# Mirrored token groups, mask by matmul, unnormalised tokens and a ten-place gather ring in a mixer and expert kernel on eight cores

**Profiler page.** One profiled execution on the slowest core, in us unless ns is written; L12 is line 12 of the kernel. 1 busy time (PEld: TensorE's weight loads), 2 busy tenths in 40 slices (PEclk: granted clock), 3 DMA queues, 4 the chain that ended last, 5 costly groups with the idle time before them and its releaser, 6 DMA issues.

```text
span 390.9 us, 5650 instructions; the slowest of 8 cores (377.4 to 390.9 us)
## 1 busy us (share of the span) xinstructions
PE 221.0 (57%) x2288; PEld 140.8 (36%) x2288; DVE 188.5 (48%) x429; ACT 119.7 (31%) x292; POOL 106.4 (27%) x87
## 2 busy tenths in 40 slices
PE   0957992799899996764533823336524233333331
PEld 0947950389699794343201600004200000000000
DVE  1547989332262137532484476443287334443341
ACT  3657321212411223550414214211245211122114
POOL 1327803000100004020323422533414234525510
PEclk9996998698999999895555855556855555555555
DMA  7999888070799935997299799999798999999980
GB/s 181 303 321 342 287 239 293 0 216 2 218 291 311 342 135 177 287 341 274 86 299 324 266 306 318 333 338 324 231 307 299 296 319 341 329 342 330 341 307 13
DMA packets 21635, 103.69 MB, mean 265 GB/s; under 512 B 2628, under 2 KB 3780, under 8 KB 13416
## 3 DMA queue, kind: packets, MB, share of 16 engines
q0 software_dynamic: 9216, 67.11, 52.1%
q1 hardware_dynamic: 12392, 36.21, 29.7%
HBM read 103.05 MB, written 0.26 MB: 264 GB/s over the span
## 4 chain that ended last, share of the span: by engine, by line
DMA 40%; PE 29%; DVE 15%; ACT 7%; issue 5%; SPq 1%; POOL 1%; POOLq 0%; ACTq 0%; PEldq 0%; DVEq 0%
DMA rows<-in_w_experts,eidx 30%; PE ps L987 11%; DMA wb<-in_w_blocks 6%; DVE rows L925 5%; PE ps L1238 4%; PE ps L1205 3%; PE ps L1157 3%; DMA xr<-in_x_rows 2%; DMA xt_raw<-in_x_turned 2%; PE ps L1112 2%; PE ps L1063 2%; ACT diag L583 1%; ACT acts L578 1%; POOL rows L401 1%; PE ps L1180 1%
## 5 line engine op out<-in xcount | busy, mean ns | idle before, releaser
L1238 PE MATMUL ps<-rows,diag 128*32 128x256 f32 x512 | 64.9, 598 | 118.7 <-ACT diag L583 118.4
L401 POOL DMA_INDIRECT rows<-in_w_experts,eidx x64 | 78.8, 1232 | 190.7 <-PE ps L1238 142.8
L925 DVE SCALAR_TENSOR_TENSOR rows<-rows,hgd 128x1024 f32<-128x1024 f32 x64 | 78.3, 1226 | 104.0 <-DMA rows<-in_w_experts,eidx 103.9
L1238 PEld LDWEIGHTS ps<-rows,diag 128*32 128x32 f32 x512 | 13.3, 136 | 165.7 <-ACT diag L583 163.2
L578 ACT ACTIVATE acts<-dots,stat 128x1 f32<-128x1 f32 x64 | 18.9, 295 | 137.3 <-DVE rows L925 137.1
L987 PE MATMUL ps<-xt_h,wk_h 128*128 128x272 f32 x64 | 20.8, 325 | 17.1 <-DVE xt_l L653 16.8
L1205 PE MATMUL ps<-wb,hg_t 128*32 128x128 f32 x384 | 15.8, 321 | 10.1 <-DMA wb<-in_w_blocks 7.5
L583 ACT ACTIVATE diag<-gmask,acts 128x32 f32<-128x32 f32 x64 | 20.6, 321 | 2.1
L987 PEld LDWEIGHTS ps<-xt_h,wk_h 128*128 128x128 f32 x64 | 13.8, 215 | 18.0 <-POOL wk_l L372 17.4
L987 PE MATMUL ps<-xt_l,wk_h 128*128 128x272 f32 x64 | 20.1, 314 | 0.0
L987 PE MATMUL ps<-xt_h,wk_l 128*128 128x272 f32 x64 | 20.0, 312 | 0.0
(11 more groups left out here) (207 smaller groups left out, 411.9 us busy)
## 6 DMA issues: line engine op xcount, KB each, us to landing
wb<-in_w_blocks SPq DMA_DIRECT2D x48, 512.0 KB, 10.9
xt_raw<-in_x_turned SPq DMA_DIRECT2D x8, 272.0 KB, 6.9
wk_raw<-in_wk_chunks SPq DMA_DIRECT2D x8, 256.0 KB, 5.5
xr<-in_x_rows SPq DMA_DIRECT2D x4, 512.0 KB, 8.5
wx<-in_w_blocks SPq DMA_DIRECT2D x4, 512.0 KB, 19.4
rows<-in_w_experts,eidx POOLq DMA_INDIRECT x64, 9.1
rope<-in_rope SPq DMA_DIRECT2D x1, 544.0 KB, 8.4
decay<-in_decay SPq DMA_DIRECT2D x1, 288.0 KB
```

The source lines that it names most:

```text
L401: nc.gpsimd.indirect_dma_start(out=rows[:, n % GRING, :, :].rearrange("p a d -> p (a d)"), out_offset=None, in_=w_experts, in_offset=bass. ...
L925: nc.vector.scalar_tensor_tensor(rows[:, n % GRING, 0, :], rows[:, n % GRING, 0, :], 1.0, hgd[:, w, :], ALU.mult, ALU.mult, accum_out=dots ...
L1238: ins = nc.tensor.matmul(ps[tile32(a), w, 0:QUARTER], diag[:, n % DRING, :], rows[:, n % GRING, 1, a * QUARTER:(a + 1) * QUARTER], start=F ...
```

**Old kernel.**

- median of 3 runs: 390.87 us (390.39 to 394.43)
- span of the profiled execution, slowest core: 390.9 us (other cores from 377.4)
- busy PE, DVE, ACT, POOL: 221.0, 188.5, 119.7, 106.4 us
- DMA moved: 103.69 MB, mean 265 GB/s
- of these by the gathers (q0): 67.11 MB, 52.1% of 16 engines' span
- chain that ended last: DMA 40%, PE 29%, DVE 15%, ACT 7%, issue 5%

**Reference program.**

```python
def mixer_sublayer(h, ...):
    a = rmsnorm(h, norm_w)
    mq, mk, mv, mo, rq, rk, rv, rg, gates = split(a @ w_in)      # 4 + 4 heads of 128
    h_m = mlstm_heads(mq, mk, mv, i_pre, f_pre)                   # gates cumulated, weights exp(d - max), causal
    out_m = head_norm(sigmoid(mo) * h_m)
    ret = retention_heads(rotary(rq), rotary(rk), rv)             # causal, decays by position
    out_r = silu(rg) * head_norm(ret)
    return concat([out_m, out_r]) @ w_out

def peer_ffn(x, ...):                                             # for each token, 8 heads
    s = einsum(x @ w_query, sub_keys)                             # 2 sides of 128 keys
    top, eidx = top 16 of the sums of the two sides' top 16
    gate = softmax(top)
    act = gelu(sum(w_down[eidx] * x))
    return sum(gate * act * w_up[eidx])

h = h + mixer_sublayer(h, ...);  h = h + peer_ffn(rmsnorm(h), ...);  out = rmsnorm(h)
```

**Patch.** Core c takes the 32-token groups c and 15 - c rather than two neighbours. All cores use one fixed token order, so the first wave's window is slots 0 to 287 for every core, and the second's is all 544. The causal cut comes as a table with rows that join the gate rows in a matmul, and the maxima are taken from PSUM by VectorE. The token rows are used as loaded, in plain float32, and the reciprocal norm is multiplied into the turned weights. Weight blocks get 32 slots; loads of blocks are grouped anew. The gather ring has 6 places up to the twelfth gather and 10 behind it.

```diff
-OWN0 = TOK - NQ
-OWN = slice(OWN0, TOK)
+NA = SMALL + SEQ // 2
+NB = TOK - NA
+WIN = [NA, TOK]
+TILES = [3, 5]
...
-SLOTS = 24
-EXTRA = 4
+SLOTS = 32
...
-GRING = 4
-DRING = 4
+DRING = 8
...
+ROW_PLACES = ([A_R1 + 8192 * n for n in range(4)] + [A_R6 + 8192 * n for n in range(2)]
+              + [A_R4 + 8192 * n for n in range(4)])
+EARLY_PLACES, RING_FULL = 6, 12
+
+def place_of(n):
+    if n < RING_FULL:
+        return n % EARLY_PLACES
+    return (n - RING_FULL + EARLY_PLACES) % len(ROW_PLACES)
...
+            sp.wait_ge(kb_done, 2)
+            for b in range(B_MK, B_O):
                 load_block(b)
-            sp.wait_ge(xn_split, KT)
...
+            sp.wait_ge(q_done, 1)
+            for b in range(B_O, B_V):
+                load_block(b)
...
+            sp.wait_ge(rs_done, WAVES)
+            sp.wait_ge(xs_lo, 1)
+            for b in range(B_V, B_WO):
                 load_block(b)
             sp.wait_ge(qp_done, 4)
-            for b in range(B_V, B_V + 4):
+            for b in range(B_WO, B_PA):
                 load_block(b)
             sp.wait_ge(s_done, WAVES)
...
+            for b in range(B_PA, B_PB):
                 load_block(b)
             sp.wait_ge(v_done, 2 * WAVES)
-            for b in range(B_PB + EXTRA, B_END):
+            for b in range(B_PB, B_END):
                 load_block(b)
...
-            pool.wait_ge(px_done, 4 * WAVES)
             for n in range(GATHERS):
...
-                if n >= GRING:
-                    pool.wait_ge(added, n - GRING + 1)
+                if n == 4:
+                    pool.wait_ge(px_done, 4 * WAVES)
+                if n == RING_FULL:
+                    pool.wait_ge(wo_done, WAVES)
+                last = use_of(n)[1]
+                if last is not None:
+                    pool.wait_ge(added, last + 1)
...
+            def highest(w):
+                dve.wait_ge(u_done, w + 1)
+                nc.vector.tensor_reduce(max_b[:, w:w + 1], B_OUT[w], AX.X, ALU.max)
+                link(nc.vector.tensor_reduce(max_u[:, w:w + 1], U_OUT[w], AX.X, ALU.max))
+                nc.vector.tensor_scalar(neg_m[:, w:w + 1], max_u[:, w:w + 1], -1.0, 0.0, ALU.mult, ALU.min).then_inc(m_ready, 1)
...
+            nc.tensor.matmul(U_OUT[0], ind, gu[U_ROWS, SEG0], start=True, stop=True)
+            nc.tensor.matmul(B_OUT[0], ind, gb[U_ROWS, 0:NA], start=True, stop=True).then_inc(u_done, 1)
+            turned_scores(0)
...
-                nc.tensor.matmul(out_ap, xn_h[STACK, 0, f], pt_h[w][STACK, 0, :], start=True, stop=False)
-                for t in range(1, KT):
-                    ins = three(out_ap, (xn_h[:, t, f], xn_l[:, t - 1, f]), (pt_h[w][:, t, :], pt_l[w][:, t, :]), False, t == KT - 1)
+                nc.tensor.matmul(out_ap, xs_h[0:STRIPS, f], pts[w][0:STRIPS, :], start=True, stop=False)
+                for t in range(1, TILES[w]):
+                    ins = nc.tensor.matmul(out_ap, xr[:, t - 1, f], pt[w][:, t - 1, :], start=False, stop=t == TILES[w] - 1)
...
-    return np.concatenate([r.results[c]["out_dram"] for c in range(CORES)], axis=0)[None]
+    result = np.empty((SEQ, D), np.float32)
+    for c in range(CORES):
+        result[own_slots(np, c).reshape(-1) - PAD - META] = r.results[c]["out_dram"]
+    return result[None]
```

More of the change, by code:

```diff
@@ L83, with use_of, mixer_peer_kernel @@
 A_KEYS = A_VECS + 96
[L84 to L95, removed]
-def slot_at(s):
[L99 to L113, removed]
+A_STAT = A_KEYS + 1024
+A_XRES = A_STAT + 384
+A_DEC = A_XRES + 2048
+A_GU = A_DEC + 3328
+A_GB = A_GU + 3328
+A_XO = A_GB + 2304
+A_RBC = A_XO + 2048
+A_PMR = A_RBC + 2176
+A_R1 = A_PMR + 6656
+A_R3 = A_R1 + 32768
+A_R4 = A_R3 + 32768
+A_R5 = A_R4 + 32768
+A_R6 = A_R5 + 32768
+A_R7 = A_R6 + 20480
+A_END = A_R7 + 34816
+ROW_PLACES = ([A_R1 + 8192 * n for n in range(4)] + [A_R6 + 8192 * n for n in range(2)]
[5 more added lines that the diff above has]
+    return (n - RING_FULL + EARLY_PLACES) % len(ROW_PLACES)
+def use_of(n):
+    before = [m for m in range(n) if place_of(m) == place_of(n)]
+    return len(before), before[-1] if before else None
+def slot_at(s):
+    return A_R1 + 4096 * s
+def mixer_peer_kernel(nc, x_first, x_second, x_small, x_rows, x_own, x_own_turned, wk_chunks, w_blocks, w_gates, vecs_in, consts_in,
+                      decay_in, cut_u, cut_b, rope_in, own_rope_in, keys_in, gain2_in, final_gain, w_experts, out):
     ctx = ExitStack()
@@ L139, in mixer_peer_kernel @@
[L139 to L147, removed]
@@ L172, in mixer_peer_kernel @@
[L172 to L179, removed]
@@ L215, in mixer_peer_kernel @@
[L215 to L221, removed]
+        stat = place("stat", A_STAT, [P, 96])
+        sums, rstd = stat[:, 0:8], stat[:, 8:16]
@@ new lines, in mixer_peer_kernel @@
+        own_r, row_r, neg_r, max_u, neg_m, max_b, floor_c, den, hden = (stat[:, 16 + 2 * n:18 + 2 * n] for n in range(9))
+        head_stats, head_mv, head_rs = stat[:, 34:46], stat[:, 46:50], stat[:, 50:52]
+        squares, norm2, last_squares, last_norm, own_sq = (stat[:, 52 + 2 * n:54 + 2 * n] for n in range(5))
+        ones = stat[:, 62:63]
+        x_res = place("x_res", A_XRES, [P, WAVES, QUARTER])
+        decay = place("decay", A_DEC, [P, NA + TOK])
+        gu = place("gu", A_GU, [P, U_END])
@@ new lines, in mixer_peer_kernel @@
+        gb = place("gb", A_GB, [P, TOK])
+        xo = place("xo", A_XO, [P, KD, NQ])
+        r_bc = place("r_bc", A_RBC, [P, TOK])
+        xa_raw = place("xa_raw", A_R7, [P, KD, NA])
+        xa_l = place("xa_l", A_R7, [P, KD, NA], F32R)
+        xa_h = place("xa_h", A_R7 + 9216, [P, KD, NA], F32R)
+        xb_raw = place("xb_raw", A_R7 + 18432, [P, KD, NB])
+        xb_l = place("xb_l", A_R7 + 18432, [P, KD, NB], F32R)
+        xb_h = place("xb_h", A_R7 + 26624, [P, KD, NB], F32R)
+        wk_h = place("wk_h", A_R4, [P, KD, RH * P], F32R)
@@ new lines, in mixer_peer_kernel @@
+        wk_raw = place("wk_raw", A_R4 + 16384, [P, KD, RH * P])
+        wk_l = place("wk_l", A_R4 + 16384, [P, KD, RH * P], F32R)
+        xr = place("xr", A_R6, [P, 4, D])
+        xs_h = place("xs_h", A_R6 + 16384, [P, D], F32R)
+        wb = place("wb", A_R1, [P, SLOTS, D])
+        krot = place("krot", A_R3, [P, RH, TOK])
+        kshift = place("kshift", A_R3 + 8704, [P, 2, NA])
+        rope = place("rope", A_R3 + 11008, [P, 2, TOK])
+        wg = place("wg", A_R3 + 15360, [P, KD, G_ROWS])
@@ new lines, in mixer_peer_kernel @@
+        wg_split = place("wg_split", A_R3 + 17408, [P, KD, 2, G_ROWS], F32R)
+        own_rope = place("own_rope", A_R3 + 21504, [P, 2, P])
+        gf_rows = place("gf_rows", A_R3 + 22528, [MH, TOK])
+        gt_rows = place("gt_rows", A_R3 + 24704, [MH, TOK])
+        xs_raw = place("xs_raw", A_R3 + 26880, [STRIPS, D])
+        junk0 = place("junk0", A_PMR, [P, WAVES, QUARTER])
+        junk1 = place("junk1", A_PMR, [P, D])
+        log_r = place("log_r", A_PMR + 4480, [MH, TOK])
+        q_rows = place("q_rows", A_R5, [P, 2, 2, P])
@@ new lines, in mixer_peer_kernel @@
+        q_t = place("q_t", A_R5 + 2048, [P, 2, 2, 2, NQ])
+        q_sin = place("q_sin", A_R5 + 4096, [P, 2, P])
+        qp_rows = place("qp_rows", A_R5 + 5120, [P, WAVES, D])
+        qpt_h = place("qpt_h", A_R5 + 13312, [P, KD, WAVES, P], F32R)
+        qpt_l = place("qpt_l", A_R5 + 21504, [P, KD, WAVES, P], F32R)
+        pm = [place("pm0", A_PMR, [P, NA]), place("pm1", A_PMR + 2304, [P, TOK])]
+        pr = [place("pr0", A_PMR + 1152, [P, NA]), place("pr1", A_PMR + 4480, [P, TOK])]
+        pts = [place(f"pts{w}", A_R7 + 1024 * w, [P, 2 * P], F32R) for w in range(WAVES)]
@@ new lines, in mixer_peer_kernel @@
+        pt = [place("pt0", A_R7 + 2048, [P, 2, 2 * P]), place("pt1", A_R7 + 4096, [P, 4, 2 * P])]
+        pa = [place(f"pa{w}", A_R7 + 8192 + 8192 * w, [P, KD, 2 * P]) for w in range(WAVES)]
+        t_w = place("t_w", A_R7 + 24576, [P, WAVES, 2 * P])
+        silu = place("silu", A_R7 + 26624, [P, WAVES, P])
+        y_rows = place("y_rows", A_R7 + 27648, [P, 2, P])
+        y_t = place("y_t", A_R7 + 28672, [P, 2 * HEADS, Q])
+        hg = place("hg", A_R7 + 29696, [P, QUARTER])
+        hg_t = [place(f"hg_t{w}", A_R7 + 30720 + 1024 * w, [P, 2 * P]) for w in range(WAVES)]
@@ new lines, in mixer_peer_kernel @@
+        pq_rows = place("pq_rows", A_R7 + 32768, [P, 2, P])
+        qx = place("qx", A_R7 + 33792, [P, 2, P])
+        hgd = [place(f"hgd{w}", A_R7 + 8192 + 8192 * w, [P, D]) for w in range(WAVES)]
+        gmask = place("gmask", A_R7 + 12288, [P, 2, TOPK, Q])
+        sel_t = place("sel_t", A_XO, [P, 4, P])
+        gain2 = place("gain2", A_RBC, [P, QUARTER])
+        fgain = place("fgain", A_RBC + 1024, [P, QUARTER])
+        h_own = place("h_own", A_DEC, [P, WAVES, QUARTER])
+        junk = place("junk", A_DEC + 2048, [P, QUARTER])
@@ new lines, in mixer_peer_kernel @@
+        sc_rest = place("sc_rest", A_GU, [P, 2, NKEY])
+        cand = place("cand", A_GU + 1024, [P, TOPK, TOPK])
```

(188 more changed lines are left out.)

702 lines of the change are left out of this document (300 added, 402 removed).

**After the run.** The edit saved 3.5% of the run time.

| | before | changed |
|---|---|---|
| median | 391.12 us (390.39 to 394.43) | 376.21 us (376.14 to 377.49) |
| ratio, 95% interval | | 0.9645 (0.9601 to 0.969) |
| the same, run again beside the last experiments | 392.85 us (386.96 to 401.39) | 376.46 us, ratio 0.9648 (0.9581 to 0.9715) |
| span of the profiled core | 390.9 us | 374.4 us |
| first and last gather issued | 149.6, 372.1 us | 135.5, 338.0 us |

The changed kernel is 3.5% faster.

What follows compares the result with a forecast made beforehand. The prediction took the kernel to be bound by its DMA engines behind the first gather. From 390.9 us it took 14 us for the ring and 2 us for the first gather, giving 375 us, range 360 to 389.

Steps and rivals of the forecast that it cites:

- the gather ring: Six places up to the twelfth gather and ten behind it take back about 14 of 23 us of idle DMA.
- the parts ahead of it: Work before the first gather: fewer scored tokens and fewer waits, against plain float32 matmuls and 24 blocks loading; 2 us in all.
- Where the ring pays: Idle DMA while four places are taken: 20 us between 140 and 200 us, 3 us from 200 to 240.
- the DMA-bound stretch behind it: Behind the first gather, queues 99% busy at 324 GB/s from 300 to 360 us; a deeper ring can't make it faster.
- PE stand for 23.45 us: Before the second block set of the expert query, PE stands 23.45 us and adds nothing, so no place comes free.
- The first gather: Issued at 149.6 us before; the second term, changes to the work ahead of it, was given 2 us in all.
- The blocks: Weight blocks still land late and the second unit's routing waits; 24 value, output and first query blocks start close together, 39 us.
- The path to slower: Blocks asked for only after the scores push the first gather to about 170 us: about 397 us; chance of slower 0.09.

**Why the prediction was right in its total and wrong in its path.**

The kernel took 376.2 us where 375 us (360 to 389) was predicted. The forecast was 14 us from the gather ring and 2 us from the parts ahead of it. If the ring is changed first and the rest after it, the two came to about 12 and 2 us, but on a path that the prediction didn't have; that the 2 us fitted is luck.

**Main cause.** The deeper gather ring carries most of the gain, in its later part, from the thirteenth gather on. With the ring alone changed the kernel before fell to 0.9689 of its time (0.9604 to 0.9773), about 12 us of 391; all changes together gave 0.9648 (0.9581 to 0.9715). With only four gathers in flight from the thirteenth on, and all else as changed, the kernel took 389.6 us, which is the kernel before (ratio 0.9965) and about 14 us more than the changed one. The terms don't simply add, though. With the changed kernel's ring put back to four places throughout it took 383.6 us, where the kernel before took 392.0 us on the same chip: so the parts ahead of the ring are worth 8 us with four places, the six early places cost 6 us of that, and the ten places behind them give about 14 us.

**Where the ring pays: this step failed in the changed kernel.** The prediction took its 14 us from idle DMA between 140 and 240 us, 20 of 23 us of it before 200 us, where a full ring waits for PE and PE for weight blocks, and said that the DMA-bound stretch behind it can't become faster. With the ring alone changed, the share between 180 and 200 us did rise, from 0.53 to 0.92, and that between 140 and 180 us didn't (0.73 and 0.71). In the changed kernel the share between 180 and 200 us fell to 0.41, with ten gathers issued in place of eight before GpSimd had to wait. The gain came behind it: the rate rose from 301 to 329 GB/s (200 to 240 us), from 307 to 335 (240 to 300 us) and from 324 to 346 (300 to 360 us). The first two rises go with a share that rose from 0.93 to 0.99. With four places the engines ran short of work around a query and its routing: PE took the third unit's query at 268 to 276 us before, and between 270 and 280 us the share was 0.75 at 224 GB/s; with ten places it took it at 259 to 265 us, and between 260 and 270 us the share was 1.00 at 342 GB/s. From 240 to 300 us the eight cores moved 298 to 321 GB/s before, 302 to 330 with four in flight late, and 334 to 337 in the changed kernel.

The third rise happened at a share of 0.99 before and 1.00 after. "99% busy" was taken for the floor of the time. Over all cores the rise is smaller than on the slowest one: from 300 to 350 us the eight cores moved 321 to 332 GB/s before, 329 to 336 with the changed kernel's ring back at four places, 323 to 336 with four in flight late, 332 to 342 with the ring alone changed, and 337 to 341 in the changed kernel. That is 4% from before to changed, and it isn't settled how much of it is the ring's, nor why the rate differs at the same share. The Trainium skill, "DMA: Bandwidth & Descriptors", section "Specifications", gives about 358 GB/s as the limit of HBM for one core. The 337 to 341 GB/s of these 50 us agree with it and stand near it; from 340 to 360 us the slowest core of the changed kernel read 362 GB/s, slightly above that figure, and there the measurement decides.

**A reading that was wrong.** The prediction had PE stand for 23.45 us before the second unit's query blocks. These are the time of the last block's transfer, from issue at 158.5 to landing at 182.0 us. PE was still adding gathers, reached these queries at 172.5 us, and waited 7.5 us for blocks in all.

**The first gather: mis-sized, and its gain mis-followed.** The front was given 2 us. The first gather in fact came 14.1 us sooner, 135.5 against 149.6 us: the first key-side projection ran at 53.0 us rather than 70.7 us, since it no longer waits for the gates, and the scores were over at about 78 us rather than 96 us. With four places throughout that was worth 8 us; beside the deep ring only about 1.5 us (the ratios 0.9689 and 0.9648, whose intervals overlap). It was lost in PE's wait for the blocks of the second unit's query. They were asked for from 146 us on, when wave 1's values free their slots, and all eight of them, where four had been asked for earlier before the change; with the gathers in the same queues the last landed at 183.5 us, against 182.0 us. PE reached these queries 12.8 us sooner and waited 19.6 us rather than 7.5 us, added nothing, no place came free, and the eleventh gather went out at 191.3 us, where before the change GpSimd had gone on at 190.3 us. When these blocks were given other slots and asked for as soon as the output gates were done (the last at 117.2 us rather than 150.5 us), they filled the idle DMA between 120 and 140 us, PE no longer waited for them, and the kernel took 354.0 us, 22 us less.

**The blocks: right in kind.** The prediction had the second unit's routing still wait for late blocks, and 24 blocks loading together ahead of the first query. That happened: the chain of waits goes through the first query's blocks, whose last took 18.1 us and landed at 122.6 us, though PE itself waited for them for under 3 us. The path to slower, in which these push the first gather to 170 us, didn't come, as the scores that release the loads ended some 18 us sooner.

**What to carry to other kernels.**

A transfer queue that reads as 93% to 99% busy may still gain from more transfers in flight: compare GB/s, over all cores, and not only the share. A head start is worth what the next fixed wait leaves of it; look for the transfer that ends that wait, and for the idle stretch before it in which the transfer could have run. Deepening one stream can delay another that shares the DMA engines (here by 5 us), so the stream that someone stands for has to be asked for first. The time of a transfer in a chain of waits is not the time that an engine stood for it: read the engine's own wait beside it.

**What was not expected of the hardware.**

At a share of 0.99 to 1.00 the sixteen DMA engines of the slowest core moved anything from 317 GB/s (300 to 340 us of the kernel before) to 346 GB/s (300 to 360 us of the changed one) of the same 8 KB rows in gathers of 1 MB. The median time from issue to landing was 9.1 us with four places and 25.4 us with ten, with no loss of rate (307 and 335 GB/s from 240 to 300 us). PE ran at a granted clock of 0.50 from 300 to 360 us in both kernels (1.2 GHz of 2.4), idle for two thirds of the time, and it cost nothing that shows: over the whole changed kernel PE waited 104.5 us for the diagonals of gates, ScalarE 120.9 us for VectorE's dot products, and VectorE 86.4 us for the gathers.
